# A split-weight MLP with combined blocks: blocks of h made earlier, copies before the silu, norms one split forward, last tile by halves

**Trace summary.** How to read it: one execution, slowest core, us unless ns; L and a number is a source line. 1 busy time by engine, 2 the same in 40 slices (tenths; PEclk the granted TensorE clock), 3 DMA queues, 4 the chain that set the end, 5 groups by cost and what they waited for, 6 DMA issues and landing times. The chain is left out here.

```text
span 1787.9 us, 24527 instructions
## 1 busy us (share of the span) xinstructions
PE 1720.3 (96%) x9613; PEld 1605.9 (90%) x9613; DVE 849.3 (48%) x1031; ACT 579.5 (32%) x892; POOL 782.4 (44%) x442
## 2 busy tenths in 40 slices
PE   5999999999999999998999699999999999999998
PEld 2899999999999999998689699999999998878786
DVE  4320234867763203222346988888888884010101
ACT  4531411333333111000444334344433444332321
POOL 2522322111112333342352766666666665755551
PEclk8899999999999999999899899999999999999999
DMA  9364524122201112110422122222222237958570
GB/s 371 138 229 161 151 66 118 48 71 60 65 13 48 47 35 94 41 35 19 153 93 84 50 101 100 95 93 93 95 101 101 101 120 258 376 206 296 186 253 36
DMA packets 176452, 214.60 MB, mean 120 GB/s; under 512 B 7284, under 2 KB 150371, under 8 KB 173283
## 3 DMA queue, kind: packets, MB, share of 16 engines
q1 hardware_dynamic: 173330, 201.48, 33.3%
q10 hardware_dynamic: 3024, 11.80, 1.7%
HBM read 166.01 MB, written 45.14 MB: 118 GB/s over the span
## 5 line engine op out<-in xcount | busy, mean ns | idle before, releaser
L2486 PE MATMUL p_up<-h,wup_halves 128*128 128x384 f32 x1764 | 316.5, 337 | 4.8 <-POOL wup_halves L1985 4.8
L2486 PEld LDWEIGHTS p_up<-h,wup_halves 128*128 128x128 f32 x1764 | 310.0, 189 | 5.1 <-POOL wup_halves L1985 5.1
L2563 PE MATMUL p_down<-h,h_combined 128*128 128x512 f32 x1188 | 279.3, 395 | 9.2 <-ACT q L2199 6.7
L2563 PEld LDWEIGHTS p_down<-h,h_combined 128*128 128x128 f32 x1188 | 221.6, 187 | 66.3 <-issue 9.9
L156 POOL TENSOR_TENSOR ws_halves<-ws_raw,ones 128x1024 fp32r<-128x1024 f32 (+1 forms) x48 | 78.2, 1630 | 370.8 <-PE p_levels_and_tokens L185 149.0
L185 PE MATMUL p_ring<-h,ws_halves 128*128 128x384 f32 x1152 | 228.8, 346 | 1.1 <-ACT middle L968 1.1
L1990 POOL TENSOR_TENSOR wup_combined<-middle,wup_combined 128x512 fp32r<-128x512 f32 x84 | 163.6, 1952 | 112.7 <-ACT wup_combined L2101 111.6
L2026 POOL TENSOR_TENSOR h<-middle,h 128x1024 fp32r<-128x1024 f32 x66 | 158.7, 2415 | 104.7 <-ACT h L2182 104.6
L185 PE MATMUL p_levels_and_tokens<-h,ws_halves 128*128 128x384 f32 x1152 | 202.6, 334 | 0.0
L185 PEld LDWEIGHTS p_ring<-h,ws_halves 128*128 128x128 f32 x1152 | 197.9, 189 | 5.0 <-issue 3.8
L185 PEld LDWEIGHTS p_levels_and_tokens<-h,ws_halves 128*128 128x128 f32 x1152 | 200.0, 188 | 0.5 <-issue 0.5
(11 more groups left out here) (281 smaller groups left out, 2344.2 us busy)
## 6 DMA issues: line engine op xcount, KB each, us to landing
middle<-w_down SPq DMA_DIRECT2D x66, 512.0 KB, 3.6
hidden_scratch<-mlp_hidden SPq DMA_DIRECT2D x44, 576.0 KB, 2.8
h_combined<-hidden_scratch SPq DMA_DIRECT2D x66, 384.0 KB, 4.9
wup_raw<-w_up SPq DMA_DIRECT2D x42, 512.0 KB, 3.8
w_ada_slice<-w_ada SPq DMA_DIRECT2D x16, 1024.0 KB, 7.3
ws_raw<-w_in SPq DMA_DIRECT2D x28, 512.0 KB, 4.1
w_ada_first<-w_ada SPq DMA_DIRECT2D x8, 1024.0 KB, 17.7
ws_raw<-w_bgate SPq DMA_DIRECT2D x16, 512.0 KB, 3.9
```

The costliest lines, as they stand in the source:

```text
L2486: last = pe.matmul(pu[:, bank, 0:G], weights[:, a, kt * P:(kt + 1) * P], moving[:, b, kt, :], start=(opens and j == 0 and kt == 0), stop=( ...
L2563: last = pe.matmul(out_slot(t)[:, half, :], hidden[:, a, tile * P:(tile + 1) * P], weights[:, b, half, :], start=(f == 0 and j == 0), stop ...
```

**Old kernel.**

- time, median of 3 runs: 1790.39 us (1787.91 to 1790.53)
- profiled execution: 1789.58 us, span 1787.9 us
- mean granted TensorE clock: 0.984 of full speed
- busy, share of the span: PE 96%, DVE 48%, ACT 32%, POOL 44%

**Reference program.**

```python
m, S, cb = token_mixer(h, ...)                       # ends with the product with w_o
x = x + gt1 * rmsnorm(m, g_post_mix[l])
h = rmsnorm(x, g_pre_ffn[l]) * (1.0 + sc2) + sh2
gate, val = jnp.split(h @ w_up, 2, axis=-1)          # 1024 x 5632
gate, new_buf = causal_dwconv(gate, buf, conv_w)     # width 3 along the tokens
ff = (jax.nn.silu(gate) * val) @ w_down              # 2816 x 1024
x = x + gt2 * rmsnorm(ff, g_post_ffn[l])
```

**Modification.**

1. `b11`, `b12`, `b22` are computed on VectorE before the residual of the sample tile, `b21` before the low half of the sample tile; before, all four came behind that. ScalarE takes their high halves in `norms` of the sample tile and between the last three tiles. The weight sums of slice 1 are split before its tiles A11 and A12, on ScalarE and on GpSimd.
2. In slice 1 ScalarE copies p5 out of PSUM before `silu(0)`, not behind it.
3. In the last slice `value_second` stands inside the convolution, after its first three steps.
4. The norms of a down round come one `down_hi` earlier on ScalarE, and the tile that reuses the bank waits for the second square (`out_norm`) instead of the reciprocal root (`out_rstd`). `down` waits for its operands at tile 0 only.
5. The last tile's matmuls run for the first half of the columns, then for the second; its gate product, residual and store are halved too.

```diff
@@ gpsimd
                     block_lo(0)
                     block_lo(1)
+                    block_lo(2)
+                    for n in (S1, S2, S4, S3):
+                        sum_lo(1, n)
                     tile_lo(1, A11)
                     tile_lo(1, A12)
-                    sum_lo(1, S1)
-                    sum_lo(1, S2)
-                    sum_lo(1, S4)
-                    block_lo(2)
-                    sum_lo(1, S3)
                     tile_lo(1, A21)
                     tile_lo(1, A22)
                     block_lo(3)
@@ scalar
                         if following is not None:
                             z_hi(following, s)
+                        if meanwhile is not None:
+                            block_hi(meanwhile)
                         act.wait_ge(sem("x1"), t + 1)
...
-                    norms(NPT // 2, 0, None)
+                    norms(NPT // 2, 0, None, 0)
 
                     for t in range(WHOLE, NT):
                         act.wait_ge(sem("mid_h"), t + 1)
                         act.activation(h[:, 0, :, t * P:(t + 1) * P], last_full(t), ACT.Copy).then_inc(sem("mid_hi"), 1)
+                        if t > WHOLE:
+                            block_hi(t - WHOLE)
                     act.preload_act_table_set("silu_and_others")
...
-                    block_hi(0)
-                    block_hi(1)
-                    block_hi(2)
+                    for n in (S1, S2, S4, S3):
+                        sum_hi(1, n)
                     block_hi(3)
-                    act.wait_ge(sem("d_gate"), 1)
+                    tile_hi(1, A11)
+                    tile_hi(1, A12)
                     act.activation(U[:, 2:2 + 2 * G].rearrange("p (g t) -> p g t", t=G), pu[:, 0:2, 0:G], ACT.Copy) \
                         .then_inc(sem("first_gate"), 1)
                     third_gate(0)
-                    tile_hi(1, A11)
-                    tile_hi(1, A12)
-                    for n in (S1, S2, S4, S3):
-                        sum_hi(1, n)
                     tile_hi(1, A21)
                     tile_hi(1, A22)
...
                         keep("p1", f, u2_bank(f))
-                        silu(f - 1)
+                        if f > 1:
+                            silu(f - 1)
...
                         keep("p5", f, C12)
+                        if f == 1:
+                            silu(0)
...
-                        act.wait_ge(sem("tile_mm"), t + 1)
+                        act.wait_ge(sem("last_half" if t == NT - 1 else "tile_mm"), 1 if t == NT - 1 else t + 1)
                         for half in range(2):
-                            if half:
+                            if half and t == NT - 1:
+                                act.wait_ge(sem("tile_mm"), NT)
+                            elif half:
                                 act.wait_ge(sem("out_gated"), 2 * t + 1)
...
-                        if q in (KF + 7, 2 * KF + 7):
+                        if q in (KF + 6, 2 * KF + 6):
@@ vector
+                    dve.wait_ge(sem("mid_lo"), SLOTS + 3)
+                    dve.wait_ge(sem("mid_h"), WHOLE)
+                    made(dve.tensor_tensor(b11, b12, b11, ALU.subtract))
+                    dve.sem_inc(sem("t_made"), 1)
+                    dve.wait_ge(sem("mid_lo"), SLOTS + WHOLE)
+                    made(dve.tensor_tensor(b12, b22, b12, ALU.subtract))
+                    made(dve.tensor_tensor(b22, b22, b11, ALU.subtract))
+                    dve.sem_inc(sem("t_made"), 2)
                     residual(NPT // 2, 0, True)
...
                     low_half(NPT - 1)
-                    low_half(NPT)
...
                     made(dve.tensor_tensor(b21, b21, b22, ALU.subtract))
                     dve.sem_inc(sem("t_made"), 1)
+                    low_half(NPT)
...
-                        conv3(dve, link, U, Us, y, [fw[:, w:w + 1] for w in range(3)])
+                        for n, step in enumerate(conv3_steps(dve, link, U, Us, y, [fw[:, w:w + 1] for w in range(3)])):
+                            if f == KF - 1 and n == 3:
+                                value_second(f)
+                            step()
...
+                    def last_tile():
+                        t, part = NT - 1, lambda ap, half: ap[:, half * HALF:(half + 1) * HALF]
+                        for half in range(2):
+                            if half:
+                                dve.wait_ge(sem("out_norm"), 4 * t + 3)
+                            else:
+                                dve.wait_ge(sem("out_squared"), NT)
+                            dve.tensor_tensor(part(gated[t % 2], half), out_slot(t)[:, half, :], part(gate[1], half), ALU.mult) \
+                                .then_inc(sem("out_gated"), 1)
+                        dve.wait_ge(sem("out_gated"), 2 * NT)
+                        dve.wait_ge(sem("out_rstd"), NT)
+                        dve.wait_ge(sem(f"x1_in{t}"), 16)
+                        for half in range(2):
+                            x = part(Xo[t % len(Xo)], half)
+                            dve.scalar_tensor_tensor(x, part(gated[t % 2], half), stat[:, t, 4:5], x, ALU.mult, ALU.add) \
+                                .then_inc(sem("y"), 1)
@@ tensor, down
-                                pe.wait_ge(sem("out_rstd"), t - 3)
-                        for half in range(2):
+                                pe.wait_ge(sem("out_norm"), 4 * (t - 4) + 3)
+                        for half in halves:
...
-                    for tile in range(3):
+                    for tile, halves in ((0, (0, 1)), (1, (0, 1)), (2, (0,)), (2, (1,))):
                         for q in range(STEPS_DOWN - TAIL, STEPS_DOWN):
-                            down(q, tile)
+                            down(q, tile, halves)
```

More of the change, by code:

```diff
@@ L1931, in _ @@
                             x1_in(8)
-                    for t in range(6, NT):
+                    for t in range(6, NPT):
                         y_out(t)
+                    for half in range(2):
+                        part = slice(half * HALF, (half + 1) * HALF)
+                        sp.wait_ge(sem("y"), NT + half)
+                        sp.dma_start(y_sample_rows[:, part], Xo[NPT % len(Xo)][:, part]).then_inc(sem(f"y_out{NPT}"), 16)
                     sp.wait_ge(sem("history_out"), 16 * len(HISTORY))
-                    for t in range(NT):
+                    for t in range(NPT):
                         sp.wait_ge(sem(f"y_out{t}"), 16)
+                    sp.wait_ge(sem(f"y_out{NPT}"), 32)
                 @block.gpsimd
@@ L2039, in _, with block_hi, norms @@
                     act.preload_act_table_set("natural_log_exp_and_others")
-                    def norms(u, s, following):
+                    def block_hi(n):
+                        act.wait_ge(sem("t_made"), n + 1)
+                        if n == 0:
+                            act.wait_ge(sem("m_mm"), NT + 1)
+                        if n == 3:
+                            act.wait_ge(sem("direct_g1"), 1)
+                        act.activation(T_halves[n][:, 0], T_full[n], ACT.Copy).then_inc(sem("t_hi"), 1)
+                    def norms(u, s, following, meanwhile=None):
                         t = u * 2 + s
@@ L2255, in _ @@
                             residual(i + 1, s, False)
+                    b11, b12, b21, b22 = (B_full[n] for n in ((0, 0), (0, 1), (1, 0), (1, 1)))
+                    made = Link(dve, sem("t_step"))
+                    dve.wait_ge(sem("mid_lo"), SLOTS + 3)
[6 more added lines that the diff above has]
+                    dve.sem_inc(sem("t_made"), 2)
                     residual(NPT // 2, 0, True)
@@ L2391, in _ @@
                         conv(f)
-                        value_second(f)
+                        if f < KF - 1:
+                            value_second(f)
                     value_first(KF - 1)
@@ L2399, in _ @@
                         part = lambda ap, half: ap[:, half * HALF:(half + 1) * HALF]
-                        dve.wait_ge(sem("tile_mm"), t + 1)
                         if t >= 2:
                             dve.wait_ge(sem("y"), t - 1)
+                        if t == NT - 1:
+                            last_tile()
+                            break
+                        dve.wait_ge(sem("tile_mm"), t + 1)
                         dve.tensor_tensor(part(gated[t % 2], 1), out_slot(t)[:, 1, :], part(gate[t // NPT], 1), ALU.mult) \
@@ L2540, in _, with down @@
                         block_product(wa[:, A22], T_halves[3], C21, False).then_inc(sem("p4"), 1)
-                    def down(q, tile):
+                    def down(q, tile, halves=(0, 1)):
                         f, n, t = q % KF, q % len(hidden_slots), q // KF * 3 + tile
                         weights, hidden = wd_slot(q), hidden_slots[n]
-                        pe.wait_ge(sem("wd_lo"), q + 1)
-                        pe.wait_ge(sem(f"hidden_in{n}"), 16 * (q // len(hidden_slots) + 1))
+                        if tile == 0:
```

(4 more changed lines are left out.)

**Estimate beforehand.** TensorE was taken to bound the kernel everywhere, leaving only its gaps to win: 12.5 (entry) + 7.5 (down rounds) + 1.2 (end) = 21.2 us, so 1769 us; for new waits of slice 2 it said 1770, range 1765 to 1777.

**Outcome.** The edit saved 1.2% of the run time.

| | before | changed |
|---|---|---|
| median | 1789.39 us (1787.91 to 1790.53, 4 runs) | 1768.07 us (1766.93 to 1769.08, 4 runs) |
| ratio, 95% interval | | 0.9881 [0.9869, 0.9892] |
| profiled span | 1787.9 us | 1765.2 us |
| PE busy | 1720.3 us | 1715.0 us |

The change takes 21.3 us. First the two views of the page that answer to those of before: the slices (now 44.1 us wide) and the down projection's matmuls, as in the earlier trace rows.

The account below looks back on a forecast made before the run.

Parts of the forecast that it names:

- The gaps that can be won, each with its slow stretch: Entry to slice 1: TensorE gaps of 4.79 and 9.62 us plus slow matmuls after them, 2.6 + 2.1 us; in all 19.1 us.
- I keep 12.5 us: Entry to slice 1: 12.5 of 19.1 us won, the rest going to new waits and VectorE standing still while GpSimd runs.
- VectorE held up by GpSimd's earlier subtractions: Entry to slice 1: GpSimd's earlier blocks may hold up the sample tile's low half by 2 to 3 us.
- The convolution starts about 5 us earlier: First convolution: blocks fill VectorE's idle time and leave GpSimd work ahead of it, so it starts about 5 us earlier.
- the 9.62 us go: Entry to slice 1: with p5 copied ahead of the silu that waited for the first convolution, TensorE's 9.62 us gap goes.
- The feared wait for that hidden product and for the splits of the next slice: Up projection: the third combined product needs slice 0's hidden product, now due about the convolution's end; slice 2's splits follow closer.
- Down projection, 7.5 us forecast: Down rounds, 9.2 us of gaps: norms about 3 us earlier cover 6.7, the convolution's reordering most of the rest; 7.5 us.
- End, 1.2 us forecast: Last tile: one half squared early, gate product beside the root; last operation ends about 1 us earlier, store in two; 1.2 us.
- The way to end slower (about 1795 us): Last tiles: GpSimd's earlier blocks lock VectorE out, TensorE starves over 20 us at the low clock; time about 1795 us.

**Why the prediction was right, and which terms were off.**

It forecast 1770 us, range 1765 to 1777; the kernel takes 1768.07 us, 21.3 us less than before. The main cause is that TensorE's gaps at two places were closed or shortened: at the entry to the second column slice of the up projection (10.6 us between the same matmuls of both traces) and at the two changes of round of the down projection (7.7 us). Each on the old kernel alone, the copy moved ahead of the silu took 3.5 us, the earlier combined blocks and weight sums 7.1 us, and the norms' earlier start with the shorter wait 7.9 us. Another 2.1 us came, by the traces, from one reordered addition and 1.4 us from the end. The last 0.9 us between the traces lies ahead of the entry and is put down to scatter: in the six other runs the same point lay anywhere from 961.05 to 963.01 us, in no order that follows the edits.

That the sum comes so close is partly luck. The gain at the entry was put 1.9 us too high and that of the down projection 2.3 us too low, and the two cancel.

- **The gaps that can be won, each with its slow stretch: 19.1 us at the entry.** Right to 0.3 us. Before, 4.79 + 9.62 us of idle time were followed by 2.5 and 2.5 us lost at a low clock (24 matmuls in 6.87 us instead of 4.33; 12 and 24 in 4.18 and 4.84 instead of 2.24 and 4.33; the prediction left out the second of these). The changed kernel has one gap of 6.38 us and 11.03 - 8.60 = 2.4 us of slow stretch. 19.4 - 8.8 = 10.6 us, which is what the two traces show between the same matmuls.
- **"I keep 12.5 us" of those 19.1: too much by 1.9 us.** The mis-sized term is VectorE held up by GpSimd's earlier subtractions. I had the sample tile's low half (the fine part of the last tokens' operand, which TensorE waits for) 2 to 3 us late; it ended at 987.36 us instead of 978.84, 8.5 us late, since two of GpSimd's operations held up two of VectorE's in a row (4.54 us for a subtraction of 1.2, 4.97 for one of 1.8), and TensorE stood for 6.38 us. With GpSimd made to wait until that low half was done the three operations took 1.22, 1.75 and 1.22 us and the gap went; with only the fourth combined block b21 moved behind the low half the gap was 4.40 us. So GpSimd's operations make it, and b21's place adds its own length. That last run took 1767.35 us, no faster than the changed kernel, as two short waits came up behind.
- **That gap isn't free to take.** With GpSimd made to wait, TensorE stood for 6.43 us one step later, for the low half of the first weight block that GpSimd then made late; a single run took 1766.36 us. Closing the gap in VectorE's order only moved it into GpSimd's.
- **"The convolution starts about 5 us earlier": wrong, though the gain came.** The first convolution started 1.7 us earlier, only 0.8 us if the 0.9 us ahead of the entry are taken off. The silu behind it began 6.8 us earlier, mostly because the convolution was shorter: from its first operation to the silu it took 10.4 us (996.89 to 1007.33) in place of 15.5 (998.61 to 1014.12). In that time GpSimd was busy for 15.4 us before and 8.0 after: two of its block subtractions used to fall into it (4.49 and 3.46 us), now one does (3.49 us). With the earlier blocks alone the silu came as early as in the changed kernel (45.8 us after the transposes that open the entry, against 51.6 before), with the copy moved alone it did not (51.7). Which of GpSimd's operations held the convolution is read from the traces; no run took that apart.
- **With the copy ahead of the silu "the 9.62 us go".** The gap went, but not its price. Alone on the old kernel it was worth 3.5 us (1785.63 against 1789.16), since the hidden product of the first slice, which the prediction had as the next limit, then came 4.46 us late. The earlier blocks alone were worth 7.1 us (1782.04) and cut the same wait from 9.6 to 2.1 us without touching it. Both edits work on one path: the first convolution and what waits behind it. Their gains add up to 10.6 us (11.3 between the same matmuls of the traces), about what both have together.
- **The feared wait for that hidden product and for the splits of the next slice** didn't come: the product ended at 1009.94 us and TensorE reached its use at 1012.96.
- **Down projection, 7.5 us forecast, 9.8 found.** The norms' earlier start and shorter wait, without the other parts, took 7.9 us (1781.25 against 1789.16); 6.7 us of waits became 0.4. With the start put back and the shorter wait kept, the changed kernel lost 5.6 us again. The start moved by 3.9 us against TensorE (from 0.9 us behind the first matmuls of the new round to 3.1 us ahead of them), where the prediction had about 3. The part above 6.7 us is that each gap also breaks a run of pipelined matmuls: 6 alone take 1.64 us, while 384 in a row take 89.84, so 6 take 1.40; four such breaks make 1.0 us. The reordered addition took the whole 1.8 us wait and 0.3 more.
- **End, 1.2 us forecast, 1.4 found.** From the last matmul to the end of the last store's issue it takes 3.31 us in place of 4.15; the other 0.6 us are behind the issue, where a store of half the size is the last. Both are read from the traces; no run had this part alone.
- **The way to end slower (about 1795 us)** was that GpSimd's earlier blocks starve TensorE for over 20 us. They did hold VectorE, but TensorE stood for 6.38 us and lost 2.4 us more at the low clock.

VectorE and GpSimd don't share the time, one waits: the Trainium skill, "SBUF — State Buffer", section "SBUF: two separate sides", says that a VectorE operation with two SBUF inputs and a GpSimd operation that reads SBUF take a shared pair of ports as an exclusive lock for the whole instruction. The VectorE operations in question are subtractions of two operands in SBUF, and the traces here agree: 4.54 and 4.97 us beside GpSimd, 1.22 and 1.75 without.

**What to carry to other kernels.**

A gap bears the name of the last releaser, not of what it is worth: two edits on one path were worth 3.5 and 7.1 us where the gaps they closed and opened by name said 11.7 and less than nothing. So follow what each engine would wait for next, and add the slow stretch behind a long gap. Work moved into idle time of GpSimd isn't free if VectorE is on the path there; count how many VectorE operations it can hold in a row, as the waits add up. At the changes of round, starting the chain of small operations one step early together with a looser wait took 6.3 of 6.7 us of waits, while the looser wait alone took 1.1.

**What the hardware showed that I had not expected.**

VectorE's operations alternate with GpSimd's when both have work: in the changed kernel GpSimd's two subtractions took 8.9 us, one after the other, and VectorE's two ended 1.1 and 1.6 us behind them in turn. Each GpSimd subtraction took 4.4 to 4.5 us where it takes 3.5 alone, so the wait costs GpSimd too. A small VectorE operation loses as much as a large one, 3.2 to 3.3 us each: with GpSimd's blocks put behind the low half, 128x512 operations of 0.69 us took 3.89 and 4.00 us.

```profile
981.69 3.89 DVE L2328 TENSOR_TENSOR middle<-middle,wup_raw 128x512 f32<-128x512 f32 x1
985.50 4.00 DVE L2330 TENSOR_TENSOR middle<-wup_raw 128x512 f32<-128x512 f32 x1
```

The clock after the changed kernel's gap, in the view by stretches (stretch, length, PE busy, granted clock, DMA share, GB/s): 0.50, the lower level of 1.2 GHz, just behind it, and at its full level of 2.4 GHz from 998.4 us on.

```profile
987.50:991.00 3.50, 3.50 (x11) 0.50 0.02 5
991.00:998.00 7.00, 7.00 (x37) 0.87 0.00 0
998.40:1010.00 11.60, 11.60 (x68) 1.00 0.32 92
```

And behind the two gaps of the kernel before:

```profile
995.10:1002.00 6.90, 6.88 (x26) 0.62 0.26 76
1015.80:1019.80 4.00, 4.00 (x13) 0.50 0.01 4
```

The three gaps at the entry, 4.79 and 9.62 us before and 6.38 us after the change, all had such a stretch behind them, worth 2.4 to 2.5 us. That price does not follow from the gap's length: with GpSimd made to wait a gap of 6.43 us cost 1.7 us more (24 matmuls in 6.04 us for 4.33), and with the blocks alone a gap of only 2.14 us cost as much (12 and 24 in 3.34 and 4.94 us for 2.24 and 4.33). The gaps of 1.7 us at the changes of round had none: the granted clock was 1.00 on either side of them.
